# Root mean square of the first norm applied after the in-projection instead of before it

## The diff under test

The root is no longer multiplied into the token tile: the raw tile is transposed, split and multiplied. The roots go to a tile `x_root`, one column for each token tile, and for the units with the tokens on the free axis to a row that is equal on all partitions: four diagonal tiles of roots, one product with ones, and a copy (`spread_roots`). `take` multiplies by one or the other: ScalarE by its scale operand where tokens are on the partitions, VectorE by the row elsewhere. So queries, keys, the convolution's input, the mLSTM's output gate and the branch gates have one pass of VectorE more, from PSUM to SBUF, and the steps that read PSUM before now read SBUF. The last three taps of the convolution become a step of their own (`conv_sum`), one half later. The order of the first steps is changed too, and five of the nine later warm-up products are left out. GpSimd makes a copy of the row for the gates, because the exponentials of the mLSTM overwrite the first one.

```diff
--- before
+++ after
@@ -36,7 +36,7 @@
 
-WARM_UP = (6, 9)
+WARM_UP = (6, 4)
 
...
@@ -230,11 +230,16 @@
 
-    steps += [("norm", 0), ("split_weights", 0), ("norm_turn", 0), ("norm_split", 0), ("split_weights", 1),
-              ("split_weights", 2), ("norm", 1), ("split_weights", 3), ("norm_root", 1), ("norm_scale", 1)]
-    after(1, ("norm_turn", 1), ("norm_split", 1), ("norm", 2))
-    after(2, ("norm_turn", 2), ("norm_split", 2), ("norm", 3))
-    after(4, ("norm_turn", 3), ("norm_split", 3), ("split_weights", 4), ("split_weights", 5))
+    steps += [("split_weights", 0), ("norm_turn", 0), ("norm_split", 0), ("split_weights", 1)]
+    before(1, ("split_weights", 2), ("split_weights", 3), ("norm_turn", 1), ("norm_split", 1), ("norm", 0),
+           ("norm_root", 0))
+    before(3, ("norm_turn", 2), ("norm_split", 2), ("norm", 1), ("norm_root", 1))
+    after(3, ("split_weights", 4), ("split_weights", 5))
+    before(5, ("norm_turn", 3), ("norm_split", 3), ("norm", 2), ("norm_root", 2))
+    before(6, ("norm", 3), ("norm_root", 3))
+    before(7, ("spread_roots", 0))
+    for p in range(2 * PAIRS):
+        after(group_end(UNIT["fox_q" if p < PAIRS else "fox_k"], p % PAIRS), ("fox_low", p))
 
...
@@ -267,8 +272,9 @@
         g = group_end(UNIT["conv_q" if c < 4 else "conv_k"], c % 4) - 1
-        after(g + 1, ("conv_tanh", c))
-        after(g + 2, ("conv_silu", c))
+        after(g + 1, ("conv_sum", c))
+        after(g + 2, ("conv_tanh", c))
+        after(g + 3, ("conv_silu", c))
     for p in range(PAIRS):
...
@@ -388,7 +394,7 @@
         spread.append((step, n))
-        if step == "norm" and n != 1 and n < 3 * NT + 2:
+        if step == "norm" and NT <= n < 3 * NT + 2:
             spread += [("norm_root", n), ("norm_scale", n)]
...
@@ -469,6 +476,9 @@
         dwt = at("dwt", 56, [P, TOK])
+        fq_scaled, fk_scaled = at("fq_scaled", 70.5, [P, PAIRS, TOK]), at("fk_scaled", 78.5, [P, PAIRS, TOK])
+        row_root, row_root_late = at("row_root", 56, [P, TOK]), at("row_root_late", -57, [P, TOK])
+        root_diag = at("root_diag", 62.25, [P, TOK])
         conv_u = at("conv_u", 58, [P, 2, TOK + 16])
...
@@ -787,6 +799,10 @@
 
+            pool.wait_ge(s_row_root, 1)
+            pool.wait_ge(s_fturn, N_FOX)
+            pool.tensor_copy(row_root_late[:], row_root[:]).then_inc(s_row_late, 1)
+
             pool.wait_ge(s_value, X0)
...
@@ -850,37 +866,34 @@
                 if k == "fox_q":
-                    act.activation(fq_hi[:, j, :], b[:], ACT.Copy, scale=FOX_HD ** -0.5).then_inc(s_qhigh, 1)
+                    taken(act, g)
+                    copy(fq_hi[:, j, :], fq_scaled[:, j, :]).then_inc(s_qhigh, 1)
                 elif k == "fox_k":
-                    copy(fk_hi[:, j, :], b[:]).then_inc(s_qhigh, 1)
+                    taken(act, g)
+                    copy(fk_hi[:, j, :], fk_scaled[:, j, :]).then_inc(s_qhigh, 1)
                 elif k == "fox_v":
-                    copy(fox_v[:, j, :], b[:]).then_inc(free, 1)
+                    act.wait_ge(s_xroot, j + 1)
+                    copy(fox_v[:, j, :], b[:], scale=x_root[:, j:j + 1]).then_inc(free, 1)
                 elif k == "ml_v":
-                    copy(ml_v[:, j, :], b[:]).then_inc(free, 1)
+                    copy(ml_v[:, j, :], b[:], scale=x_root[:, j:j + 1]).then_inc(free, 1)
                 elif k in ("conv_q", "conv_k"):
                     c = j + (4 if k == "conv_k" else 0)
-                    if c == 0:
-                        act.wait_ge(s_const, N_CONST)
-                    if c >= 2:
-                        act.wait_ge(s_acc, c - 1)
-                    copy(conv_u[:, c % 2, 3:3 + TOK], b[:]).then_inc(s_conv_u, 1)
+                    taken(act, g)
                     if c >= 2:
...
                     act.wait_ge(s_prep, 1)
-                    act.activation(conv_acc[:, c % 2, :], b[:], ACT.Identity, scale=conv_taps[:, c, 3:4],
-                                   bias=conv_bias[:, c:c + 1]).then_inc(free, 1)
+                    act.activation(conv_acc[:, c % 2, :], conv_u[:, c % 2, 3:3 + TOK], ACT.Identity,
+                                   scale=conv_taps[:, c, 3:4], bias=conv_bias[:, c:c + 1]).then_inc(s_conv_u, 1)
                 elif k == "ml_o":
-                    act.activation(ml_th[:, j, :], b[:], ACT.Tanh, scale=0.5).then_inc(free, 1)
+                    taken(act, g)
+                    act.activation(ml_th[:, j, :], ml_th[:, j, :], ACT.Tanh, scale=0.5).then_inc(s_mo, 1)
                 elif k in ("gate_fox", "gate_ml"):
...
                     dst = gate_f[:, t, :] if k == "gate_fox" else gate_m[:, j, :]
-                    if k == "gate_ml" and order(n) == 1:
-                        act.wait_ge(s_merged, 4)
-                    if k == "gate_ml" and order(n) == 0:
-                        act.wait_ge(s_silu, 2 * 4)
+                    taken(act, g)
                     col = t + (KT if k == "gate_ml" else 0)
                     act.wait_ge(s_prep, 1)
-                    act.activation(dst, b[:], ACT.Tanh, scale=0.5, bias=gate_bias[:, col:col + 1]).then_inc(free, 1)
+                    act.activation(dst, dst, ACT.Tanh, scale=0.5, bias=gate_bias[:, col:col + 1]).then_inc(s_tgate, 1)
                 elif k == "mem_k":
...
@@ -1201,33 +1220,44 @@
                 if k == "fox_q":
-                    dve.wait_ge(s_qhigh, j + 1)
-                    dve.scalar_tensor_tensor(fq_lo[:, j, :], b[:], FOX_HD ** -0.5, fq_hi[:, j, :].bitcast(F32),
-                                             ALU.mult, ALU.subtract).then_inc(free, 1)
+                    group_done(dve, g)
+                    dve.wait_ge(s_row_root, 1)
+                    dve.scalar_tensor_tensor(fq_scaled[:, j, :], b[:], FOX_HD ** -0.5, row_root[:],
+                                             ALU.mult, ALU.mult).then_inc(free, 1)
                 elif k == "fox_k":
-                    dve.wait_ge(s_qhigh, PAIRS + j + 1)
-                    dve.tensor_tensor(fk_lo[:, j, :], b[:], fk_hi[:, j, :].bitcast(F32), ALU.subtract)\
-                       .then_inc(free, 1)
+                    group_done(dve, g)
+                    dve.tensor_tensor(fk_scaled[:, j, :], b[:], row_root[:], ALU.mult).then_inc(free, 1)
                 elif k in ("conv_q", "conv_k"):
                     c = j + (4 if k == "conv_k" else 0)
-                    u, acc = conv_u[:, c % 2, :], conv_acc[:, c % 2, :]
-                    taken(dve, g)
-                    for q in range(CONV_K - 1):
-                        ins = dve.scalar_tensor_tensor(acc, u[:, q:q + TOK], conv_taps[:, c, q:q + 1], acc,
-                                                       ALU.mult, ALU.add)
-                        if q < CONV_K - 2:
-                            link(ins)
-                    ins.then_inc(s_acc, 1)
+                    group_done(dve, g)
+                    if c == 0:
+                        dve.wait_ge(s_const, N_CONST)
+                    if c >= 2:
+                        dve.wait_ge(s_acc, c - 1)
+                    dve.tensor_tensor(conv_u[:, c % 2, 3:3 + TOK], b[:], row_root[:], ALU.mult).then_inc(free, 1)
+                elif k == "ml_o":
+                    group_done(dve, g)
+                    dve.tensor_tensor(ml_th[:, j, :], b[:], row_root[:], ALU.mult).then_inc(free, 1)
+                elif k in ("gate_fox", "gate_ml"):
+                    t = 4 * order(n) + j
+                    dst = gate_f[:, t, :] if k == "gate_fox" else gate_m[:, j, :]
+                    if k == "gate_ml" and order(n) == 1:
+                        dve.wait_ge(s_merged, 4)
+                    if k == "gate_ml" and order(n) == 0:
+                        dve.wait_ge(s_silu, 2 * 4)
+                    group_done(dve, g)
+                    dve.wait_ge(s_row_late, 1)
+                    dve.tensor_tensor(dst, b[:], row_root_late[:], ALU.mult).then_inc(free, 1)
                 elif k == "up_fox":
...
                     t = 4 * order(n) + j
-                    taken(dve, GROUP0[UNIT[f"gate_fox{order(n)}"]] + j)
+                    dve.wait_ge(s_tgate, 8 * order(n) + j + 1)
                     dve.scalar_tensor_tensor(gate_f[:, t, :], gate_f[:, t, :], 1.0, b[:], ALU.add, ALU.mult)\
...
                     t = 4 * order(n) + j
-                    taken(dve, GROUP0[UNIT[f"gate_ml{order(n)}"]] + j)
+                    dve.wait_ge(s_tgate, 8 * order(n) + 4 + j + 1)
                     dve.scalar_tensor_tensor(gate_m[:, j, :], gate_m[:, j, :], 1.0, b[:], ALU.add, ALU.mult)\
...
@@ -1251,6 +1281,22 @@
 
+            def fox_low(p):
+                value, high, low = (v[:, p % PAIRS, :] for v in ((fq_scaled, fq_hi, fq_lo) if p < PAIRS else
+                                                                 (fk_scaled, fk_hi, fk_lo)))
+                dve.wait_ge(s_qhigh, p + 1)
+                dve.tensor_tensor(low, value, high.bitcast(F32), ALU.subtract).then_inc(s_qlow, 1)
+
+            def conv_sum(c):
```

(82 more changed lines are left out.)

## The program it belongs to

```python
def rms_norm(x, g):
    y = x * lax.rsqrt(jnp.mean(x * x, axis=-1, keepdims=True) + EPS)
    return y * g
xn = rms_norm(h, norm_mix)
proj = xn @ w_in
fq, fk, fv, ff, mqk, mv, mo, mi, mf, gpre = jnp.split(proj, SPLIT_POINTS, axis=-1)
y_fox = fox_attention(fq, fk, fv, ff + b_fox_f)
qk = jax.nn.silu(causal_conv(mqk, conv_w, conv_b))
mq, mk = jnp.split(qk, 2, axis=-1)
hm = mlstm_chunkwise(mq, mk, mv, mi + b_mlstm_i, mf + b_mlstm_f)   # then its own norm, times sigmoid(mo)
g_fox, g_ml = jnp.split(jax.nn.sigmoid(gpre + b_gate), 2, axis=-1)
h = h + (g_fox * (y_fox @ w_up_fox) + g_ml * (y_ml @ w_up_mlstm)) @ w_mix_out
```

## Where the time went without the edit

| | before |
|---|---|
| time, median of 3 (lowest to highest) | 933.92 us (933.86 to 934.14) |
| profiled execution: time, span | 933.78 us, 931.8 us |
| TensorE busy | 914.9 us, 98% |
| VectorE busy | 571.0 us, 61% |
| ScalarE busy | 437.9 us, 47% |
| granted TensorE clock, mean | 0.998 |
| VectorE, sum of a PSUM bank and a tile, 128x512 (L1172, x56) | 680 ns each |
| TensorE, nine warm-up products of 128 columns (L1739) | 3.04 us |

### Profiler output for the unedited kernel

The page is one execution under the profiler, slowest core; times in us unless marked ns, Lnnn a source line. Parts: engine busy times, 40 slices in busy tenths (PEclk is TensorE's granted clock), DMA queues, the critical chain, the costliest instruction groups (busy, mean ns, idle before and its releaser), DMA issues.

```text
span 931.8 us, 11944 instructions
## 1 busy us (share of the span) xinstructions
PE 914.9 (98%) x4578; PEld 752.7 (81%) x4578; DVE 571.0 (61%) x1034; ACT 437.9 (47%) x762; POOL 21.8 (2%) x44
## 2 busy tenths in 40 slices
PE   7999999999999999999999999999999999999996
PEld 6878778777787888889888778988888888888885
DVE  5534777423557645778233545668847966884796
ACT  5544466534433314336243543366346435634644
POOL 5000000000000000000000000000000000000002
PEclk9999999999999999999999999999999999999999
DMA  8411222122201552343421432130432252043202
GB/s 275 131 33 63 91 91 63 42 78 91 91 1 46 178 185 91 113 136 119 176 91 45 136 136 91 46 134 3 154 117 91 82 190 91 1 147 124 91 1 91
DMA packets 44689, 92.11 MB, mean 99 GB/s; under 512 B 1764, under 2 KB 1864, under 8 KB 44632
## 3 DMA queue, kind: packets, MB, share of 16 engines
q1 hardware_dynamic: 43048, 86.02, 27.3%
q0 software_dynamic: 1568, 5.32, 1.7%
q10 hardware_dynamic: 16, 0.00, 0.0%
HBM read 89.24 MB, written 2.10 MB: 98 GB/s over the span
## 4 chain that ended last, share of the span: by engine, by line
PE 84%; DVE 9%; ACT 5%; issue 2%; POOL 1%; ACTq 0%; POOLq 0%; DVEq 0%
PE bank L1514 60%; PE bank L1553 14%; DVE w_lo L1129 2%; DVE conv_acc L1216 2%; PE bank L1678 1%; PE bank L1727 1%; ACT w_hi L823 1%; PE bank L1566 1%; PE bank L1664 1%; PE bank L1705 1%; PE bank L1692 1%; DVE peak L1383 1%; PE bank L1620 1%; DVE w_lo L1125 1%; PE bank L1647 1%
## 5 line engine op out<-in xcount | busy, mean ns | idle before, releaser
L1514 PE MATMUL bank<-act_hi,w_hi 128*128 128x512 f32 (+1 forms) x640 | 247.7, 387 | 0.1
L1514 PE MATMUL bank<-act_hi,w_lo 128*128 128x512 f32 (+1 forms) x640 | 242.8, 379 | 0.0
L1514 PE MATMUL bank<-act_lo,w_hi 128*128 128x512 f32 (+1 forms) x640 | 242.4, 379 | 0.0
L1125 DVE TENSOR_TENSOR w_lo<-stage,w_hi 128x1024 fp32r<-128x1024 f32 x136 | 162.3, 1236 | 60.9 <-ACT w_hi L823 60.7
L823 ACT ACTIVATE w_hi<-stage 128x1024 fp32r<-128x1024 f32 x136 | 136.3, 1051 | 97.3 <-PE bank L1553 38.2
L1514 PEld LDWEIGHTS bank<-act_hi,w_lo 128*128 128x128 f32 x640 | 120.4, 188 | 23.0
L1514 PEld LDWEIGHTS bank<-act_hi,w_hi 128*128 128x128 f32 x640 | 120.6, 188 | 22.2 <-DVE w_lo L1125 0.6
L1514 PEld LDWEIGHTS bank<-act_lo,w_hi 128*128 128x128 f32 x640 | 120.6, 188 | 21.3
L1514 PE MATMUL bank<-w_hi,act_hi 128*128 128x512 f32 x192 | 76.6, 399 | 3.8 <-DVE act_lo L1337 2.2
L1129 DVE SCALAR_TENSOR_TENSOR w_lo<-stage,gain_col,w_hi 128x512 fp32r<-128x512 f32 x88 | 60.3, 748 | 26.1 <-ACT w_hi L823 26.1
L1514 PE MATMUL bank<-w_hi,act_lo 128*128 128x512 f32 x192 | 74.9, 390 | 0.0
(11 more groups left out here) (286 smaller groups left out, 1340.9 us busy)
## 6 DMA issues: line engine op xcount, KB each, us to landing
stage<-in_w_in SPq DMA_DIRECT2D x20, 1024.0 KB, 5.0
stage<-in_w_mlp_in SPq DMA_DIRECT2D x16, 1024.0 KB, 5.2
stage<-in_w_mlp_out SPq DMA_DIRECT2D x16, 1024.0 KB, 5.7
stage<-in_w_xkv SPq DMA_DIRECT2D x8, 1024.0 KB, 5.0
stage<-in_w_mix_out SPq DMA_DIRECT2D x4, 1024.0 KB, 5.0
stage<-in_w_xq SPq DMA_DIRECT2D x4, 1024.0 KB, 5.8
stage<-in_w_xo SPq DMA_DIRECT2D x4, 1024.0 KB, 5.0
x_tok<-in_x SPq DMA_DIRECT2D x4, 512.0 KB, 7.4
```

The lines of the kernel that those rows point to most:

```text
L1125: dve.tensor_tensor(w_lo[:, r:r + 2, :], stage_pair(pair), w_hi[:, r:r + 2, :].bitcast(F32), ALU.subtract).then_inc(s_low, 1)
L1514: ins = pe.matmul(dst, still[q], moving[q], start=(k == 0 and q == 0), stop=(k == nk - 1 and q == 2))
```

## Expected

TensorE was taken to bound the kernel, standing still only in a few places. 933.9 - 1.6 (start less spreading) + 0.4 (added VectorE passes) = 932.7 us; predicted 932.6 us, range 930.6 to 934.8.

## On the chip

New time over old: 1.0034, so close to no change.

| | before | changed |
|---|---|---|
| time, median (lowest to highest) | 933.89 us (933.65 to 934.41) | 937.05 us (936.47 to 937.50) |
| ratio, 95% interval | | 1.0034 (1.0024 to 1.0044) |
| profiled execution: time, span | 933.78 us, 931.8 us | 936.47 us, 934.3 us |

A forecast was written before the change was run, and what follows sets the result against it.

The forecast's parts named there:

- an earlier start: At the start, transposing raw tiles takes squares and roots off the path; second tile's first matmul some 3.6 us sooner.
- the spreading of the roots: After the start, TensorE waits about 1 us for roots and diagonal tiles; the spreading product adds about 1 us.
- 36 passes more on VectorE: Later passes over 128x512, 0.68 us each, 24 us in all, should mostly hide; 0.4 us charged.
- idle 8 us of 30 in one stretch: From 120 to 150 us VectorE is idle 8 us, TensorE never, so the added passes should mostly hide.
- the second tile's matmuls: At the start, predicted near 15.8 us instead of 19.44, some 3.6 us sooner.
- the first matmul: At the start, predicted near 8.7 us instead of 9.70, 1 us sooner; the first split still waits for its weights.
- a wait of 1 and a product of 1: Root spreading: 3.5 us to the diagonal tiles, 2.73 covered by matmuls, about 1 us waited; product about 1 us.
- The way to the other side: Ahead of the score chains, five passes of 0.68 us come through, 1.8 us more: 936.0 us; slower given 0.22.
- a row that the prediction read: From 265 to 290 us TensorE loses 1.9 us while VectorE works 16.5 of 25; 0.4 us charged.

## Looking back

### Why the prediction was wrong

The prediction was a gain of 1.3 us (its terms add up to 1.2): 3.6 us from an earlier start, 2 us back for the spreading of the roots, and 0.4 us for 36 passes more on VectorE. The kernel became 3.2 us slower, 937.05 us after 933.89.

**The main cause is the added passes of VectorE: the 16 on the gates alone cost 2.7 us, where 0.4 us was charged for all 36.** By the starts of the same instructions on TensorE before and after the change, the mLSTM's score chain lost 2.72 us and the stretch of attention and convolution ahead of it 0.84 us, 3.56 us in all. With the 16 passes of the gates left out the kernel took 934.79 us beside 934.23 us for the kernel before, so 2.6 of the 3.2 us were gone, and TensorE's waits for the score sums were 2.0 us in three again, as before the change, instead of 3.3 us in four.

**The step that failed was to price the passes by VectorE's idle share.** The prediction read that VectorE was idle 8 us of 30 in one stretch and took the passes as mostly hidden. In that stretch TensorE did lose nothing, but the share was no guide to other places: the first large loss came between 215 and 240 us, where VectorE had worked 8.46 us of 25. What decides is the slack of the chain that a pass stands in. The mLSTM works off one score at a time: score on TensorE, reduction on VectorE, exponential on ScalarE, sum on VectorE, next score. In the kernel before, the third, the eighth, the fifteenth and the sixteenth score start 0.05 to 0.06 us after the sum that they need; the others have 0.55 to 2.02 us to spare. The matmuls' list of waits shows three of the four, with 0.22, 0.48 and 1.28 us; at the eighth TensorE is still at work on what stands ahead, and only its weight load shows a wait, of 0.19 us. Three passes stand in the chains of such scores: one cost 0.80 us at the third score, one 0.96 us at the seventh and the eighth (it used up the 0.78 us that the seventh had to spare), one 0.94 us at the fifteenth. No pass stands in the chain of the sixteenth, and at the other places the same passes cost nothing that the starts show. In all 16 passes of 0.69 us, 11 us of work, cost 2.7 us.

**A pass costs in two ways.** It takes VectorE's queue, and it delays the step that reads its output and all that stands behind that step on the other engine. With passes of the same size put aside, to an unused tile that nobody waits for, the kernel took 935.43 us, and from the first to the fifteenth score it lost 1.21 us where the changed kernel lost 2.72. So 1.2 us is VectorE's time, where the pass stands between the split of the weights and the reduction of the score, and the other 1.5 us is the order on ScalarE. At the third score, where it makes up the whole 0.80 us, the tanh stands behind the pass, the rounded half of an attention output behind the tanh, its remainder on VectorE behind that, and then the reduction. At the other two it is 0.36 and 0.33 us: the tanh and a copy of transposed scores behind it stand right ahead of the exponential. The Trainium skill, "TensorE: Matmul & The Clock Gate", section "Architectural detail: the array is 16× 32×32, not 1× 128×128", says that ScalarE and VectorE are strict first-in-first-out. This trace agrees: the rounded half, which needs nothing of the gate, starts at 227.66 us behind the gate's tanh of 227.03, and at 226.95 behind a tanh of 226.36 before.

**The start was forecast nearly rightly.** 3.6 us was said for the second tile's matmuls; they start at 16.21 us instead of 19.44, 3.2 us sooner, and the transposition of the fourth tile 3.4 us sooner. (For the first matmul 1 us was said, and it came 0.56 us sooner.) With the start alone, no spreading and no added passes, the kernel took 930.92 us, 3.3 us less than before: the earlier start is kept to the very end.

**The spreading was forecast a little low.** The roots go to all partitions by four diagonal tiles and one product with ones; this was put at 2 us, a wait of 1 and a product of 1. It cost 2.43 us: TensorE waits 1.25 us for the last of four diagonal tiles, and the product takes the other 1.18. With the product and its diagonals left out the kernel took 2.3 us less than the changed one.

**The way to the other side was named but held unlikely.** It said that five of the passes, 3.4 us, come through ahead of the score chains, with 936.0 us for the time. The place was right, and 3.56 us were lost there; that the sums lie so near is in part luck, since it was not five passes at 0.68 us but three on the gates at 0.80 to 0.96 us and 0.84 us in the stretch of attention and convolution. Start, spreading and passes as the trace has them give 933.9 - 3.37 + 2.43 + 0.84 + 2.72 = 936.5 us, the time of the profiled execution. The sign was in a row that the prediction read: of the 1.9 us that TensorE lost between 265 and 290 us before, 1.76 us are the waits ahead of the fifteenth and the sixteenth score, and the prediction set the loss beside VectorE's share of that stretch instead of asking what was waited for.

**What stays open.** The median is 0.5 us above the profiled execution: three of six runs took 936.5 to 936.7 us at a mean granted clock of 0.997, three 937.4 to 937.5 at 0.996. Where that clock is lost is not shown: with products of ones in half of TensorE's first wait the median was 937.06 us. And of the 0.84 us in the stretch of attention and convolution, leaving out the convolution's passes gave back 0.33 us, and 0.28 us go by the trace to the passes on the keys; whether the last 0.25 us come of the later place of the convolution's taps was not tried.

The Trainium skill, "Perfetto Trace Analysis", section "Identifying the Most-Contended Engine", takes occupancy as the measure by which VectorE is found to be the bottleneck or not. For the whole kernel this trace does not contradict it: VectorE was busy 61% of the time before and 63% after, and TensorE stayed the engine that bounds it. The price of one more pass can't be read from it: at 34% from 215 to 240 us one pass cost 0.80 us.

### What to carry to other kernels

Work that is moved from one operand's scale to a pass of its own on another engine is priced by the chain that it enters, not by that engine's idle share. Look in the list of waits of the busiest engine, here of TensorE's matmuls and of its weight loads, for the chains that it already waits for, however briefly: there the slack is nought. Here a pass of 0.69 us in such a chain cost 0.80 to 0.96 us, more than its own time, because steps of another engine's queue came to stand behind it, and the 13 other passes on the gates cost nothing. A gain at the start was kept to the end in this kernel, which one engine bounds throughout, so gain and losses could be added up instruction by instruction from two traces.

### What the runs showed of the hardware

In the profiled execution of the changed kernel without its passes on the gates TensorE waited 2.53 us before its first matmul, behind warm-up products and one transposition, and the granted clock then stood at its lower level. Its windows (start and end, length, busy us of TensorE, its weight loads, VectorE, ScalarE and GpSimd; the clock is third from the right):

```profile
8.00:10.00 2.00, 0.60 (x2) 0.51 (x3) 2.00 (x5) 1.51 (x3) 0.73 (x2) 0.77 1.05 401
10.00:12.00 2.00, 2.00 (x6) 1.61 (x5) 1.26 (x2) 1.17 (x2) 0.00 (x0) 0.50 1.04 419
12.00:14.00 2.00, 2.00 (x10) 1.56 (x10) 1.80 (x3) 1.42 (x3) 0.00 (x0) 0.88 1.03 397
```

At 0.50, the 1.2 GHz level, matmuls of 512 columns started every 0.43 us instead of every 0.23, and the transposition of the second tile started at 13.68 us against 12.61 in the changed kernel. Of these 1.07 us, 0.26 were there at the first matmul already (9.40 us against 9.14), so the low clock cost 0.8 us. The changed kernel's own profiled execution waited 2.92 us at the same place, the kernel before with the new start alone 2.56 us, and the kernel with the gates' passes put aside 2.52 us, and all three kept a clock of 1.00 there. So the clock fell once behind such a wait and three times not, and what decided it is not shown.
